# A two-layer decoder trunk with gathered experts: one more of each eight v rows summed by VectorE, and logits of the second tile in products of 256 columns

### Which function is being tuned?

```python
def peer_ffn(xn, w_pq, sub_keys, u_tab, v_tab):
    ...                                  # two top-16 searches give ids and gates, 8 heads x 16
    u = jnp.take(u_tab, idc, axis=0)     # rows of 1024 numbers
    a = jax.nn.gelu(jnp.einsum('cd,chkd->chk', xc, u), approximate=False)
    vv = jnp.take(v_tab, idc, axis=0)
    return jnp.einsum('chk,chkd->cd', gc * a, vv)

def fox_mixer(...):                      # blocks of 128 queries
    logits = q @ k.T + c[t] - c[s]       # per head, causal, keys up to the block's end
    probs = softmax(logits)
    ...
```

### What was edited?

`VEC_SLOTS` becomes 1, 2 and 3, so that slot 1 of each round is summed by VectorE and five slots are left to TensorE. The keys of FoX are laid out with both tiles' columns side by side, and the logits of a head are one product, one forget term and one causal term, where before the first two were made per tile of 128 keys. For the second tile this is 256 columns each; for the first it is what it was.

```diff
-VEC_SLOTS = [2, 3]
+VEC_SLOTS = [1, 2, 3]
...
+        k2T = qkT[:, :, :, :, :].rearrange("p b a h t -> p (b a h t)").rearrange("p (c n) -> p c n", c=KC)
...
-                    qkT[:, b, :, :, :].rearrange("p a c t -> p (a c) t"),
+                    k2T[:, :, b * P:(b + 1) * P],
...
-                    for s in range(b + 1):
-                        last = s == b
-                        nc.tensor.matmul(dst[:, 0, o + s * P:o + (s + 1) * P], q2T[g][:, c, :],
-                                         qkT[:, s, c // 4, c % 4, :], start=True, stop=False)
-                        ins = nc.tensor.matmul(dst[:, 0, o + s * P:o + (s + 1) * P],
-                                               ident[0:FH, 2 * c + g:2 * c + g + 1].broadcast_to([FH, P]),
-                                               neg_cumT[:, s * P:(s + 1) * P], start=False, stop=not last)
-                        if last:
-                            ins = nc.tensor.matmul(dst[:, 0, o + s * P:o + (s + 1) * P], ident16[:, :],
-                                                   causal16[:, :], start=False, stop=True)
+                    nc.tensor.matmul(dst[:, 0, o:o + n], q2T[g][:, c, :], k2T[:, c, 0:n], start=True, stop=False)
+                    nc.tensor.matmul(dst[:, 0, o:o + n], ident[0:FH, 2 * c + g:2 * c + g + 1].broadcast_to([FH, P]),
+                                     neg_cumT[:, 0:n], start=False, stop=False)
+                    ins = nc.tensor.matmul(dst[:, 0, o + b * P:o + n], ident16[:, :], causal16[:, :],
+                                           start=False, stop=True)
```

### What does the profiler show before the change?

One profiled execution on the slowest core, in us unless ns is written; L12 is line 12 of the kernel. 1 busy time (PEld: TensorE's weight loads), 2 busy tenths in 40 slices (PEclk: granted clock), 3 DMA queues, 4 the chain that ended last, 5 costly groups with the idle time before them and its releaser, 6 DMA issues.

```text
span 1663.2 us, 15455 instructions
## 1 busy us (share of the span) xinstructions
PE 1263.9 (76%) x4501; PEld 709.4 (43%) x4524; DVE 1097.8 (66%) x2335; ACT 501.5 (30%) x1381; POOL 1017.8 (61%) x1061
## 2 busy tenths in 40 slices
PE   6988866677757897786876898898887678576664
PEld 4654533343424555543342464655443245222221
DVE  2318887757686863656468778555657789965556
ACT  3222235422223421344213332155322222312212
POOL 3005767775677563475666766366566777777774
PEclk9999988898879898887987999999998889877886
DMA  7447999999999999898999999999899999999997
GB/s 286 134 152 263 416 419 419 419 408 356 416 408 419 414 399 350 322 418 333 388 415 420 419 402 419 384 380 347 293 418 418 420 406 362 349 408 420 420 420 290
DMA packets 185276, 621.45 MB, mean 374 GB/s; under 512 B 25568, under 2 KB 25568, under 8 KB 185200
## 3 DMA queue, kind: packets, MB, share of 16 engines
q0 software_dynamic: 147456, 536.94, 81.2%
q1 hardware_dynamic: 37744, 83.62, 13.2%
HBM read 619.43 MB, written 1.05 MB: 373 GB/s over the span
## 4 chain that ended last, share of the span: by engine, by line
PE 40%; DVE 22%; DMA 20%; issue 7%; POOL 6%; ACT 4%; DVEq 0%; SPq 0%; ACTq 0%; POOLq 0%
PE acc L1601 19%; DMA u_ring<-in_peer_u,ids 12%; DVE u_ring L831 10%; PE pair L1447 6%; DVE h L841 5%; PE pair L1434 5%; PE pair L1519 4%; POOL v_ring L546 4%; DMA wbuf<-in_peer_w_q 2%; POOL u_ring L532 2%; DMA wbuf<-in_fox_w_o 1%; ACT L1182 1%; DMA wbuf<-in_fox_w_q 1%; DMA wbuf<-in_kv_w 1%; ACT weights_s L1187 1%
## 5 line engine op out<-in xcount | busy, mean ns | idle before, releaser
L1601 PE MATMUL acc<-v_ring,diag 128*128 128x512 f32 x1524 | 779.2, 668 | 318.3 <-ACT diag L1195 314.9
L831 DVE SCALAR_TENSOR_TENSOR u_ring<-u_ring,pair 128x1024 f32<-128x1024 f32 x508 | 601.6, 1217 | 224.5 <-DMA u_ring<-in_peer_u,ids 219.5
L546 POOL DMA_INDIRECT v_ring<-in_peer_v,ids x512 | 499.4, 975 | 343.9 <-PE acc L1601 234.1
L532 POOL DMA_INDIRECT u_ring<-in_peer_u,ids x512 | 504.7, 986 | 280.7 <-issue 240.1
L1601 PEld LDWEIGHTS acc<-v_ring,diag 128*128 128x128 f32 x1524 | 319.5, 216 | 726.0 <-issue 563.0
L1182 ACT ACTIVATE gelus<-dots 128x4 f32<-128x4 f32 x128 | 26.2, 205 | 589.5 <-DVE u_ring L831 589.0
L841 DVE SCALAR_TENSOR_TENSOR h<-v_ring,weights_s,h 128x1024 f32<-128x1024 f32 x128 | 164.3, 1284 | 10.8 <-ACT weights_s L1187 3.4
L1195 ACT ACTIVATE diag<-ident,weights_s 128x128 f32<-128x128 f32 x381 | 125.4, 391 | 6.8
L1182 ACT ACT_TABLE_LOAD x49 | 62.9, 1283 | 195.6 <-DVE u_ring L831 195.3
L1519 PE MATMUL pair<-xT,wbuf 128*128 128x128 f32 x896 | 107.4, 282 | 16.1 <-DMA wbuf<-in_peer_w_q 14.3
L1519 PEld LDWEIGHTS pair<-xT,wbuf 128*128 128x128 f32 x896 | 106.6, 199 | 19.6 <-DMA wbuf<-in_peer_w_q 15.7
(11 more groups left out here) (195 smaller groups left out, 1014.3 us busy)
## 6 DMA issues: line engine op xcount, KB each, us to landing
wbuf<-in_peer_w_q SPq DMA_DIRECT2D x24, 1024.0 KB, 12.8
wbuf<-in_kv_w SPq DMA_DIRECT2D x10, 1024.0 KB, 9.5
u_ring<-in_peer_u,ids POOLq DMA_INDIRECT x512, 7.6
v_ring<-in_peer_v,ids POOLq DMA_INDIRECT x512, 7.5
wbuf<-in_fox_w_q SPq DMA_DIRECT2D x8, 1024.0 KB, 10.3
wbuf<-in_fox_w_o SPq DMA_DIRECT2D x8, 1024.0 KB, 10.1
wbuf<-in_gla_w_o SPq DMA_DIRECT2D x7, 1024.0 KB, 9.4
wbuf<-in_gla_w_in SPq DMA_DIRECT2D x4, 1024.0 KB, 7.7
```

The source lines that it names most:

```text
L532: pool.indirect_dma_start(u_ring[:, j, :], None, u_rows, bass.IndirectOffsetOnAxis(ap=ids[:, b, at:at + 1], axis=0)).then_inc(u_loaded[j], 16)
L546: pool.indirect_dma_start(v_ring[:, j, :], None, v_rows, bass.IndirectOffsetOnAxis(ap=ids[:, b, at:at + 1], axis=0)).then_inc(v_loaded[j], 16)
L831: nc.vector.scalar_tensor_tensor(out=u_ring[:, j, :], in0=u_ring[:, j, :], scalar=1.0, in1=near, op0=ALU.mult, op1=ALU.mult, accum_out=dot ...
L1601: ins = nc.tensor.matmul(acc[:, i, :], diag[:, k, :], v_ring[:, j, i * HALF:(i + 1) * HALF], start=False, stop=False)
```

### How fast was the old version?

| | before |
|---|---|
| median of three runs | 1654.21 us (1651.37 to 1661.05) |
| profiled execution, its own time | 1664.92 us |
| its span | 1663.2 us |
| PE / PEld busy | 1263.9 / 709.4 us |
| DVE busy | 1097.8 us |
| ACT busy | 501.5 us |
| POOL busy | 1017.8 us |
| moved by DMA | 621.45 MB, mean 374 GB/s |

### What happened to the run time?

New time over old: 1.0199, so slower.

The changed kernel takes 1687.46 us against 1655.46 us, medians of ten runs each: a ratio of 1.0199, 95% interval 1.0175 to 1.0223. It is 32 us slower. The prediction had 9 us faster, and its range ended at 1668.

A forecast was written before the change was run, and what follows sets the result against it. Gathers hold the experts most of the time, so the change acts only where the rate drops. 5 + 5 - 4 + 3 = 9 us faster gives 1645 us, between 1622 and 1668.

The forecast's parts named there:

- the price of VectorE's third sum: In 1372 to 1497 us VectorE pays about 6 further sums, 7.7 us, of which half shows: 4 us back.
- TensorE's relief: In 624 to 832 and 1040 to 1206 us, fewer TensorE sums take 5 us off each, net of the third sum.
- slower case: Third sum delays dot products of slots 5 to 7 and freeing of slot 3: 1670 us; chance of slower 0.20.
- two stretches: 624 to 832 us (362 GB/s) and 1040 to 1206 us (351 GB/s), where TensorE has most to do.
- the gathers saturate the DMA engines: In 832 to 1040 and 1497 to 1622 us, gathers at 415 and 420 GB/s; the change frees nothing there.
- The new logits: In the attention turns, one 256-column product for two saves perhaps 250 ns; 8 us of TensorE, 3 on the path.
- The count of TensorE's matmuls: TensorE loses 128 matmuls of 668 ns, 86 us busy, for the 64 slot sums moved to VectorE.

### Why was the prediction wrong?

The changed kernel took 1687.5 us where the kernel before took 1655.5 us, 32 us more. The main cause: the third sum stands, in VectorE's program, ahead of the dot products of slots 5 to 7. All that the second half of a round (its slots 4 to 7) needs hangs on those: gelus, diagonals, TensorE's four sums, the freeing of v slots 4 to 7, the gathers behind them. An unused VectorE operation of 1.22 us per round, put in that place of a kernel whose third sum was cut to 16 of 1024 columns (the short sum), made it take 1695.4 us. The same operation behind the dot product of slot 7 made it take 1665.1 us, and without it the kernel took 1656.4 us. So some 30 us of such an operation's price is its place, and some 9 us its time as such. For the sum itself the place was tried too: with slot 3's sum moved behind the dot product of slot 7 the kernel took 1669.3 us, 18 us less. That the place acts mainly through the v slots is read from GpSimd's waits (29 us more for v slots that TensorE frees, 7 us more for u slots) and wasn't isolated by a run.

Point by point:

- The step that failed is the price of VectorE's third sum. The prediction let VectorE pay in one stretch only, 1372 to 1497 us, where it is the busiest engine, and counted half of six sums there, 4 us. With TensorE's work unchanged (both engines summing slot 1) the third sum cost 40 us (1695.9 against 1656.1 us of the kernel before). Of the 41 us between the forecast of 9 us faster and the 32 us slower that were measured, 36 lie in this term; TensorE's relief (10 us counted, 8 measured) and the logits (3 counted, 0 measured) make up the rest. The sum was charged in every phase: from one adding of the accumulator to the next, the changed kernel's phases are 11, 4, 7 and 10 us longer than those of the kernel with the short sum. The prediction didn't look at phase 0 at all, where the 11 us were lost; there the rate fell from 394 to 378 GB/s in 291 to 416 us. The 42 us that the prediction had read from the chain's share, and kept for its slower case, were close.
- TensorE's relief: its sums are 19% of the chain, so the prediction put a sixth of that, 53 us, at stake, and took 5 us off in each of two stretches, net of the third sum there at a price that it doesn't state. The size that it counted came out near, but not for the reason given. Giving the slot back to TensorE as well, with three sums on VectorE, cost 8 us (1695.9 us against 1687.5). With the third sum cut to 16 columns the relief left the time where it was (1656.4 us, ratio 1.0006, 0.9993 to 1.0018), and as the short sum still costs some 8 us by an estimate (15 us of busy time, at the unused operation's 39 us for 71), the relief is worth 0 to 8 us of the 102 us of busy time that went. In the two stretches the rate hardly moved (362 to 359 and 351 to 357 GB/s). The slot taken away is in the first half of a round, where TensorE's run of summing matmuls went from 8 records of the trace to 4. The chain goes mostly through the second half's runs of 16 records: 248 of the 308 us that the sums held on it before, and 248 of 285 us after. TensorE's spared time became waiting for diagonals, 314.9 us before and 405.1 us with the short sum. The Trainium skill, page "Perfetto Trace Analysis", section "Identifying the Most-Contended Engine", says that a busy share of matmuls is a poor measure of how close TensorE is to its limit. No run here measures TensorE against its limit; what the runs show is that 102 us of its busy time went (779.2 to 677.4) and the kernel became slower.
- That the change does nothing where the gathers saturate the DMA engines was right in 1497 to 1622 us, where both kernels move 420 GB/s. In 832 to 1040 us, the other such stretch, the rate went from 415 to 409 GB/s. The stretches hold slightly different work, so whether time was lost there stays open.
- The new logits were to save 8 us of TensorE, of which 3 us count. The saving was right in size (the terms of six of the eight turns of attention fell from 22.5 to 15.8 us), but nothing counted: the logits alone took 1655.9 us, ratio 0.9992 (0.9979 to 1.0005).
- The slower case named the cause, that the third sum delays the dot products of slots 5 to 7, and gave 1670 us: the 42 us of the sum on the path were right there, and half of TensorE's 53 us taken off it was not (8 measured). It had also the later freeing of slot 3 as a cause. With the sum of slot 3 moved behind slot 7 that slot is freed later still, and the kernel was 18 us faster; and the unused operation, which no v slot waits for, cost 39 us. So the late freeing of slot 3 doesn't explain the loss.
- The count of TensorE's matmuls was halved in the sum: a product of 512 columns stands as two records, so 64 slots are 256 records and not 128. The 86 us that came of it are not far from the 102 us measured, by luck: records of neighbours overlap in time (16 records of at least 592 ns fit into 7.10 us), so that count times mean gives too much. This wasn't what failed.

The rival, that TensorE with less to do runs at a lower clock, is out as the main cause. The mean granted clock fell from 0.877 to 0.842, but with the short sum it was 0.849 at the time of the kernel before, with the slot given back 0.871 at 1695.9 us, and 0.843 and 0.846 with the unused operation in its two places, 30 us apart.

### What carries over to other kernels?

Before work is moved from one engine to another, find which half of a round the path runs through. Taking load off the run of matmuls that few wait for won 0 to 8 us here, for 102 us of busy time. Adding load ahead of what everybody waits for cost 40 us, for 82 us of busy time. On an engine that works in order, the place of an operation can weigh more than its time as such (here 30 us against 9); an unused operation of the same length, put in two places, measures that in two runs. A share of the chain says where the path ran, and becomes a gain only for the instances on that path.

### What did the runs show of the hardware?

TensorE's sums became slower as they became fewer: their mean rose from 668 to 690 ns, with a shortest record of 592 and a longest of 1222 ns in the traces of the kernel before and of the changed one. These go with the two levels of the clock, 2.4 and 1.2 GHz: in 86 to 131 us, at a granted clock of 1.00, such records have a mean of 592 ns. The second half's run of 16 records, after 5.61 us of idleness, took 9.95 us at a granted clock of 0.71, where that of the kernel before, after 0.30 us, took 7.10 us at 1.00. The Trainium skill, page "TensorE: Matmul & The Clock Gate", part 1, section "What's actually happening", says that the slow level is the default and that activity lifts it; the traces agree. In this kernel it mattered little: with the short sum, at the lower clock, the time was that of the kernel before.
